# Six unread products on TensorE ahead of each linear-attention tile's output products

### What does this kernel compute?

```python
def step(S, inp):
    qi, ki, vi, gi = inp
    b = jnp.cumsum(gi, axis=-2)
    diff = b[..., :, None, :] - b[..., None, :, :]
    decay = jnp.exp(jnp.where(causal[:, :, None], diff, -jnp.inf))
    att = jnp.einsum('bhtd,bhsd,bhtsd->bhts', qi, ki, decay)
    o = jnp.einsum('bhts,bhse->bhte', att, vi) + jnp.einsum('bhtd,bhde->bhte', qi * jnp.exp(b), S)
    b_last = b[..., -1, :]
    S = S * jnp.exp(b_last)[..., None] + jnp.einsum('bhsd,bhse->bhde', ki * jnp.exp(b_last[..., None, :] - b), vi)
    return S, o
```

### What was edited?

`outputs(n)` waits for `la_on` first, then issues six f32 products of the 128x128 identity with 256 columns of a constant weight tile, and only then waits for the masking. The products go to the half of the tile's PSUM bank that the tile's output does not use, and nothing reads them.

```diff
         LA_RING = RSLOTS
+        LA_FILL = 6
...
             def outputs(n):
                 M, i, r, c0, smp = la_tile(n)
+                if n >= 2:
+                    pe.wait_ge(S("la_on"), n - 1)
+                for _ in range(LA_FILL):
+                    pe.matmul(ps[:, 5 + 2 * (n % 2), GW:2 * GW], ident, w2all, start=True, stop=True,
+                              skip_group_check=True)
                 pe.wait_ge(S("la_attD"), n + 1)
                 la_loaded(pe, n)
                 if n >= 1:
                     pe.wait_ge(S("la_S"), n)
-                if n >= 2:
-                    pe.wait_ge(S("la_on"), n - 1)
```

### What did one profiled run look like?

The page is one execution under the profiler, slowest core; times in us unless marked ns, Lnnn a source line. Parts: engine busy times, 40 slices in busy tenths (PEclk is TensorE's granted clock), DMA queues, the critical chain, the costliest instruction groups (busy, mean ns, idle before and its releaser), DMA issues.

```text
span 2254.6 us, 33581 instructions
## 1 busy us (share of the span) xinstructions
PE 2008.1 (89%) x13707; PEld 1654.6 (73%) x13707; DVE 890.4 (39%) x1379; ACT 604.2 (27%) x1398; POOL 342.1 (15%) x558
## 2 busy tenths in 40 slices
PE   5999999999997778547888689699999999999996
PEld 4999899446997656127778144399988899988895
DVE  7111110542307765663332514533344433344435
ACT  3111111553224533222222012222222222222223
POOL 6300112332224433311000000100000000000004
PEclk9999999997555655558886589899999999999998
DMA  5111221102331100000000041021111111111112
GB/s 148 47 38 39 69 73 44 53 1 78 105 91 33 29 20 14 14 10 2 2 2 2 0 151 38 11 79 38 37 37 56 37 56 37 37 37 56 37 37 79
DMA packets 103827, 100.03 MB, mean 44 GB/s; under 512 B 15522, under 2 KB 89906, under 8 KB 103714
## 3 DMA queue, kind: packets, MB, share of 16 engines
q1 hardware_dynamic: 91266, 81.15, 12.2%
q0 software_dynamic: 6720, 17.11, 2.6%
q10 hardware_dynamic: 5728, 0.19, 0.2%
HBM read 85.78 MB, written 12.65 MB: 44 GB/s over the span
## 4 chain that ended last, share of the span: by engine, by line
PE 48%; DVE 5%; issue 4%; ACT 1%; POOL 1%; DMA 1%; POOLq 0%; SPq 0%; DVEq 0%
PE ps L416 11%; PE ps L417 11%; PE ps L418 11%; PE ps L2350 5%; PE ps L1916 1%; PE ps L1890 1%; DVE arena L2011 1%; DVE arena L2509 1%; PE ps L1937 1%; PE ps L1933 1%; PE ps L2163 1%; DMA arena<-in_w_out 1%; PE ps L2135 1%; PE ps L1961 0%; PE ps L1952 0%
## 5 line engine op out<-in xcount | busy, mean ns | idle before, releaser
L416 PE MATMUL ps<-h_split,w_split 128*128 128x384 f32 (+1 forms) x768 | 251.3, 327 | 3.4 <-DVE w_split L2493 3.4
L418 PE MATMUL ps<-h_split,w_split 128*128 128x384 f32 (+1 forms) x768 | 251.1, 327 | 0.0
L417 PE MATMUL ps<-h_split,w_split 128*128 128x384 f32 (+1 forms) x768 | 250.9, 327 | 0.0
L2520 DVE TENSOR_TENSOR arena<-arena,ps 128x1024 f32<-128x1024 f32 x144 | 175.6, 1219 | 164.2 <-PE ps L418 164.2
L417 PE MATMUL ps<-w_split,u_split 128*128 128x512 f32 (+1 forms) x576 | 224.5, 390 | 0.0
L416 PE MATMUL ps<-w_split,u_split 128*128 128x512 f32 (+1 forms) x576 | 224.4, 390 | 0.0
L418 PE MATMUL ps<-w_split,u_split 128*128 128x512 f32 (+1 forms) x576 | 224.3, 389 | 0.0
L2501 DVE TENSOR_TENSOR u_split<-above_u_split,u_split 128x384 fp32r<-128x384 f32 (+1 forms) x96 | 51.5, 537 | 296.0 <-ACT above_u_split L2474 295.9
L2453 ACT ACTIVATE w_split<-below_w_split 128x1024 fp32r<-128x1024 f32 x64 | 64.1, 1048 | 340.7 <-PE ps L418 321.7
L416 PEld LDWEIGHTS ps<-h_split,w_split 128*128 128x128 f32 x768 | 144.8, 189 | 5.1 <-issue 3.6
L416 PE MATMUL ps<-h_hi,w_split 128*128 128x384 f32 (+3 forms) x432 | 142.1, 329 | 6.0 <-DVE w_split L528 6.0
(11 more groups left out here) (380 smaller groups left out, 3801.2 us busy)
## 6 DMA issues: line engine op xcount, KB each, us to landing
below_w_split<-in_w_up SPq DMA_DIRECT2D x32, 512.0 KB, 4.9
below_w_split<-in_w_down SPq DMA_DIRECT2D x32, 512.0 KB, 3.8
w_raw<-in_w_in SPq DMA_DIRECT2D x27, 512.0 KB, 3.9
arena<-in_x_prompt SPq DMA_DIRECT2D x16, 512.0 KB, 3.8
arena<-in_cache_sb_k SPq DMA_DIRECT2D x64, 128.0 KB, 2.1
arena<-in_cache_sb_v POOLq DMA_DIRECT2D x64, 128.0 KB, 2.3
nat_scratch<-nat_stage POOLq DMA_DIRECT2D x32, 128.0 KB, 2.0
arena<-nat_scratch SPq DMA_DIRECT2D x16, 256.0 KB, 3.3
```

Source lines behind the costliest of these rows:

```text
L416: pe.matmul(out, w_hi, x_hi, start=first, stop=False)
L417: pe.matmul(out, w_hi, x_lo, start=False, stop=False)
L418: return pe.matmul(out, w_lo, x_hi, start=False, stop=last)
L2520: dve.tensor_tensor(y_acc[0:r, i, :], y_acc[0:r, i, :], p, ALU.add).then_inc(S("dn_out"), 1)
```

### How long did it take before?

| | before |
|---|---|
| median of 3 runs | 2254.59 us (2253.7 to 2254.7) |
| the profiled execution's own time | 2256.24 us |
| its span, first to last instruction | 2254.6 us |
| TensorE busy | 2008.1 us (89%) |
| VectorE busy | 890.4 us (39%) |
| ScalarE busy | 604.2 us (27%) |
| GpSimd busy | 342.1 us (15%) |
| mean granted TensorE clock | 0.86 |

### Faster or slower?

Run time went up by 0.92%.

The kernel with the six products took 2275.86 us (median of 6 runs, 2270.52 to 2284.5) against 2254.64 us before: the ratio is 1.0092, with an interval of 1.0072 to 1.0113. It became 21 us slower.

What follows compares the result with a forecast made beforehand. It took TensorE, never stopping at 1.2 GHz, to bound GLA prompt tiles, and VectorE's work if held at 2.4 GHz. Prompt tiles 14 us less, sample tiles 6 us more: 8 us less, 2246 us, range 2222 to 2295.

Steps and rivals of the forecast that it cites:

- What the products may raise: Linear-attention loop: the six products may raise TensorE's clock, since dense 128x128 products run at 1.00 in the output projection.
- The clock to be up for part of each tile only, so 0.75 us less per GLA tile and 1.0 us less per HGRN2 tile: Linear-attention loop, prompt tiles: clock up part of each tile, 8 x 0.75 + 8 x 1.0 = 14 us less.
- A GLA tile held at 2.4 GHz, put at about 8 us: GLA tile: 4.9 us plus 2.1 us of products, 7.0 us; VectorE's about 7.4 us with handovers makes it near 8.
- TensorE's gaps in the HGRN2 tiles: HGRN2 tiles: clock wanders between 0.50 and 0.97 and TensorE has gaps, 4.32 us busy of 7.00 in one stretch.
- The price of a product: Six added products per tile, priced from the output projection: 2.1 us at 2.4 GHz, 4.2 us at 1.2 GHz.
- That the moved wait costs nothing: Linear-attention loop: the moved wait is met earlier in VectorE's order, so it costs nothing.
- The sample tiles: Two sample tiles of the linear-attention loop: they stay slow and pay 3 us each, 6 us in all.
- The strongest case for a loss, 56 us more: Loop: small 32-row products drop the clock before each filler; 34 + 16 + 6 us more, 2311 us; slower overall 0.38.

Runs made afterwards that it cites:

- the new order: Against the kernel before, VectorE does tile n+3's level differences behind tile n+1's state, normalising and first masked level: 2252.09 us without the six products, 2248.92 us with them.

### Why was the prediction wrong?

Forecast was 2246 us, faster; measured were 2275.86 us, 21 us slower, inside the stated range of 2222 to 2295 us but on the other side of the 2254.64 us before. The main cause: in 11 of the 16 prompt tiles (eight of HGRN2, eight of GLA) the clock had fallen back, and the six products ran for the most part at 1.2 GHz. So they took 3.7 to 5.3 us, on the chain, while the faster work behind them returned less. In a GLA tile of 12.66 us, where 9.84 were before, they took 5.28 us, and outputs and masked scores got 2.92 us shorter. In nine of the eleven tiles the clock fell in the time in which TensorE waits for VectorE (1.1 to 3.2 us a tile) or at most 1.6 us behind it; in two GLA tiles it fell with no such wait ahead. With VectorE's program put in another order, so that TensorE does not meet that wait, the same products took under 3 us in 14 of 16 prompt tiles, and the loop, from the first tile's outputs on, became 4.8 us shorter and not 25.4 us longer.

- **What the products may raise: right.** The clock went from 0.56 to 0.78 over the recurrences. With products of the same columns on 32 x 32 of the array the clock stayed at 0.50 in the GLA tiles, each tile became 5.06 us longer, and the kernel took 2336.78 us.
- **"The clock to be up for part of each tile only, so 0.75 us less per GLA tile and 1.0 us less per HGRN2 tile": the step that failed.** The clock was up for part of each tile, but for the most part not while the products ran. It measured +1.4 us per GLA step (9.64 / 7) and +1.9 us per HGRN2 step (13.39 / 7). The 0.75 us was put between the 9.84 us of a tile at 1.2 GHz and the about 8 us of one held at 2.4 GHz, in which the products cost 2.1 us. But they were the part that ran at the lower clock, since they stand at the end of the stretch in which the clock falls, and are what lifts it.
- **A GLA tile held at 2.4 GHz, put at about 8 us: near, by luck.** It took 8.38 us, in one tile after and, with VectorE's other order, in four of seven steps. The working gave TensorE 4.9 us of its own and 2.1 us of products, and took VectorE for the limit. With the other order the trace gives 5.7 and 2.7 us, with TensorE busy 19.54 of 20 us and VectorE 16.55: TensorE's other work did not halve, the products cost more, and TensorE was the limit.
- **TensorE's gaps in the HGRN2 tiles: noted, but not placed.** The prediction named them and did not ask where they lie. They lie ahead of the direct scores, where TensorE waits for VectorE's masking, and the products lie behind the direct scores. So the gap stayed (2.95 us), the clock fell in it or just behind it, and the products came on top.
- **The price of a product: too low, by a misread row.** From the output projection it was put at 0.35 us at 2.4 GHz and 0.70 us at 1.2 GHz, with 43 records taken as two to each product of 512 columns. Eight of the 43 are records of 128 columns; a record of 512 columns takes 0.43 us, which makes 0.43 us for half a product and 2.6 us for six, where the sum had 2.1. The traces after show 2.70 / 6 = 0.45 us and, with the clock at 0.50 throughout, 5.26 / 6 = 0.88 us. At the lower clock this is 6 x 0.18 = 1.1 us a tile, at most 17 us over the 16 prompt tiles. It made the loss larger; at 4.2 us a tile the products would still have cost more than the 2.92 us that came back.
- **That the moved wait costs nothing: right.** With it alone the kernel took 2254.1 us.
- **The sample tiles: too high.** Forecast was +3 us each; the steps round the first gave +1.9 us, the last +0.5 us.
- **The strongest case for a loss, 56 us more:** the right mechanism at too large a price. It let the clock fall back before the six products in each tile. The clock did so in 11 of 16 prompt tiles, yet each time the products lifted it again, so the loss was 21 us and not 56. It blamed the small 32-row products; the runs show the fall mostly at the wait for VectorE, and in GLA tiles also among these products alone.

The tiles after tell the same by themselves. VectorE prepares the level differences of a later tile (differences of the gates' running sums, for the scores) ahead of the masking that TensorE waits for. Where that later tile is the small sample tile, or the first of the narrower GLA tiles, TensorE waits 1.2 us at most or not at all, the clock stays up, and a step takes 8.0 to 8.7 us: the last two HGRN2 steps (8.69 and 8.05 us) and the last but one of the GLA steps (8.38 us). In the steps ahead of them it is 12.1 to 13.7 us and 11.2 to 12.7 us. The last GLA step, 8.47 us, has no direct scores in it; its products took 4.0 us, since the clock fell at 900.3 us.

The Trainium skill, page "TensorE: Matmul & The Clock Gate", section "HAM oscillation — how this bites in real kernels", tells of a kernel whose TensorE waits for DMA between bursts, so that the clock falls back each time and every burst starts cold. The trace agrees in kind in nine tiles, with VectorE in the DMA's place and waits of 1.1 to 3.2 us; in two others the clock fell without one. The Trainium skill's advice there is to restructure the loop so that TensorE stays warm, or to pad the matmul's M dimension. Six unread products are padding of another kind: alone they cost 25.4 us in the loop, and in a loop put in another order they gave 4.8 us.

What stays open: in the new order the clock fell in two GLA tiles, at 823 and at 860.4 us, with no wait in the trace, during 32-row products, and the next six products took 4.9 and 4.0 us. With the two such tiles after, at 856 and 900.3 us, this makes four. So the wait is not the only thing that lets the clock fall; how much is due to the small products wasn't tried. The new order also takes more away than the wait, since each step gets shorter, and no run separates the two.

### What carries over to other kernels?

Products added to keep TensorE's clock up pay only if they start at the higher clock: look in the trace, in windows of 1 us, at which end of the filler the clock rises and where it falls. A filler behind a stretch in which the clock has dropped is paid at the low rate in each round; take the wait away first (to fill the wait itself was not tried here), price the filler at 1.2 GHz until a trace shows it faster, and take the price from records of one line and shape. Find out which engine's order makes the wait: here one rearrangement on VectorE, worth nothing that can be told alone, turned the same filler from some 25 us of loss in the loop into a gain of 2.5 to 4.8 us, which the times of the whole kernel (2248.92 us with it, 2252.09 us without) don't tell from nothing.

### What did the runs show of the hardware?

- Busy TensorE is not the same as a raised clock. With the 32 x 32 products it was busy 7.00 of 7.00 us at 0.50, and before, 6.83 of 7.00 us at 0.50 with products of mostly 32 x 64.
- Short waits were enough to be followed by a fall: in four GLA tiles after, 1.14 to 1.26 us of wait, among small products, stood before six products that took 3.9 to 5.3 us; in an HGRN2 tile, with its larger products, a wait of 1.21 us stood before six that took 2.69 us, and in the first GLA tile one of 0.89 us before six that took 2.70 us. No run tells from what length on a wait matters.
- The clock also fell with no wait just ahead, in the stretch of the 32-row products or right behind them: after at 856 us (0.96 in 855 to 856, 0.50 in 856 to 857, TensorE busy 0.91 and 1.00) and at 900.3 us, and in the new order at 823 and 860.4 us.
- An f32 product of 128 x 128 with 256 columns took 0.45 us at 2.4 GHz and 0.88 us at 1.2 GHz (2.70 and 5.28 us for six).
- The runs of some kernels scatter more than others: 2270.5 to 2284.5 us after, 2327 to 2341 us with the 32 x 32 products, 2228 to 2262 us with the new order and the products, 2239 to 2264 us with the new order alone, where 25 runs of the kernel before stayed within 12.5 us. The cause stays open.
